# The first gather of two expert layers: four PSUM banks instead of two, and gate products that wait per two channel groups

### What does this kernel compute?

```python
def _moe(x, router_w, router_b, w_gate, w_up, w_down):
    B, T, D = x.shape                                   # D = 1024
    xt = x.reshape(B * T, D)
    s = jax.nn.sigmoid((xt @ router_w).astype(f32))
    sel = s + router_b.astype(f32)
    ...
    _, eidx = lax.top_k(jnp.where(emask, sel, -jnp.inf), TOP_K)
    wts = jnp.take_along_axis(s, eidx, -1)
    wts = wts / wts.sum(-1, keepdims=True)
    gates = jnp.einsum('nk,nke->ne', wts, jax.nn.one_hot(eidx, N_EXPERTS, dtype=f32)).astype(x.dtype)
    y = jnp.zeros_like(xt)
    for e in range(N_EXPERTS):                          # D_EXPERT = 512
        h = jax.nn.silu(xt @ w_gate[e]) * (xt @ w_up[e])
        y = y + gates[:, e:e + 1] * (h @ w_down[e])
    return y.reshape(B, T, D)
```

### Which lines change?

The first gather of a layer writes its four steps into four different banks (0, 1, 4, 5) instead of using banks 0 and 1 twice. Its matmuls go by part: first the four parts that need neither of the two late remainders, for all four steps, then the part with the remainder of tile 2 for all four, then that of tile 1 for all four. No step waits for an eviction any more. The later gathers are as before. The gate products of a pair no longer wait for all eight channel groups of `Xg` at their start, but ahead of each two groups for the eviction of these two.

```diff
+        def gather_bank(q, i):
+
+            return (0, 1, 4, 5)[i] if q % 4 == 0 else i % 2
 ...
-                        m = mm(ps[:, i % 2, o:o + QUAD], XTM[h][t][0:k, P * c:P * c + P],
+                        m = mm(ps[:, gather_bank(q, i), o:o + QUAD], XTM[h][t][0:k, P * c:P * c + P],
                                SelF[q % 2][0:k, t].rearrange("p e s -> p (e s)"), h == t == 0 and c == 2 * i, h == t == 1 and c == 2 * i + 1)
 ...
             def pair(l, n0, j):
                 g, q, o = PAIRS * l + j, (PAIRS * l + j) // 2, 2 * SLOTS * (j % 2)
-                pe.wait_ge(S("xga_ready"), 2 * q + 2)
-                pe.wait_ge(S("xgb_ready"), 2 * q + 2)
                 wait(pe, S("ht_ready"), g)
 ...
                     for c in range(NC):
+                        if k == 0 and c % 2 == 0:
+                            pe.wait_ge(S(("xga_ready", "xgb_ready")[c // 2 % 2]), 2 * q + c // 4 + 1)
 ...
                 pe.wait_ge(S("sel_ready"), 4 * l + 1)
-                for i in range(2):
+                for i in range(4):
                     gather(4 * l, i, PARTS[0:4])
                 pe.wait_ge(S("xtm_lo"), 2 * l + 1)
-                for i in range(2):
+                for i in range(4):
                     gather(4 * l, i, PARTS[4:5])
                 pe.wait_ge(S("xtm_lo"), 2 * l + 2)
-                for i in range(2):
+                for i in range(4):
                     gather(4 * l, i, PARTS[5:6])
-                for i in range(2, 4):
-                    pe.wait_ge(S(("xga_ready", "xgb_ready")[i % 2]), 8 * l + i // 2)
-                    gather(4 * l, i, PARTS)
```

More of the change, by code:

```diff
@@ L1794, in gathered @@
                 for c in (2 * i, 2 * i + 1):
-                    m = f(Xg[q % 2][:, c, :], ps[:, i % 2, QUAD * (c % 2):QUAD * (c % 2) + QUAD], ACT.Identity,
+                    m = f(Xg[q % 2][:, c, :], ps[:, gather_bank(q, i), QUAD * (c % 2):QUAD * (c % 2) + QUAD], ACT.Identity,
                           scale=turn_gb[q // 4][0][:, c:c + 1], bias=turn_gb[q // 4][1][:, c:c + 1])
@@ L2433, in gathered @@
                 for c in (2 * i, 2 * i + 1):
-                    m = tsc(Xg[q % 2][:, c, :], ps[:, i % 2, QUAD * (c % 2):QUAD * (c % 2) + QUAD], turn_gb[q // 4][0][:, c:c + 1],
+                    m = tsc(Xg[q % 2][:, c, :], ps[:, gather_bank(q, i), QUAD * (c % 2):QUAD * (c % 2) + QUAD], turn_gb[q // 4][0][:, c:c + 1],
                             turn_gb[q // 4][1][:, c:c + 1], ALU.mult, ALU.add)
```

### What does the profiler show before the change?

How to read it: one execution, slowest core, us unless ns; L and a number is a source line. 1 busy time by engine, 2 the same in 40 slices (tenths; PEclk the granted TensorE clock), 3 DMA queues, 4 the chain that set the end, 5 groups by cost and what they waited for, 6 DMA issues and landing times.

```text
span 1161.6 us, 23957 instructions
## 1 busy us (share of the span) xinstructions
PE 1047.2 (90%) x10421; PEld 735.0 (63%) x10422; DVE 532.9 (46%) x1043; ACT 360.8 (31%) x730; POOL 70.1 (6%) x101
## 2 busy tenths in 40 slices
PE   3989998899999699999998899999878699999994
PEld 3977997788867554545453799876556444454532
DVE  5856446656676631212123844474445612121225
ACT  3335524443442411011111634463334211111112
POOL 2002010011000000000000112101100000000000
PEclk9999979999999689999999899999979799999997
DMA  9512020013103969999999705453845199999992
GB/s 330 205 49 56 18 68 4 3 40 112 57 37 129 419 244 423 422 422 422 423 423 391 281 1 173 151 208 135 304 171 209 68 412 423 422 423 423 422 410 78
DMA packets 57069, 273.31 MB, mean 235 GB/s; under 512 B 5169, under 2 KB 5690, under 8 KB 32898
## 3 DMA queue, kind: packets, MB, share of 16 engines
q1 hardware_dynamic: 47136, 237.58, 51.0%
q0 software_dynamic: 9200, 33.83, 8.8%
q10 hardware_dynamic: 626, 0.32, 0.1%
HBM read 265.29 MB, written 6.46 MB: 234 GB/s over the span
## 4 chain that ended last, share of the span: by engine, by line
PE 76%; DVE 10%; DMA 6%; ACT 3%; issue 2%; DVEq 1%; SPq 0%; POOLq 0%; ACTq 0%; POOL 0%
PE ps L757 70%; DMA arena<-in_moe_w_up 5%; ACT arena L1597 1%; PE ps L898 1%; PE ps L1469 1%; DVE arena L2074 1%; DMA arena<-in_cache_k 1%; PE ps L1342 1%; DVE arena L2376 1%; PE ps L1177 1%; ACT arena L1600 1%; PE ps L1294 1%; DVE pwr_lo L2080 1%; DMA arena<-in_x_prompt 0%; DVE arena L2212 0%
## 5 line engine op out<-in xcount | busy, mean ns | idle before, releaser
L757 PE MATMUL ps<-arena 64*64 64x64 f32 (+11 forms) x7576 | 589.8, 318 | 41.0 <-DVE arena L2563 10.7
L757 PEld LDWEIGHTS ps<-arena 64*64 64x64 f32 (+4 forms) x7576 | 330.0, 139 | 277.8 <-issue 216.9
L1600 ACT COPY arena<-ps 128x512 f32<-128x512 f32 (+7 forms) x304 | 125.2, 432 | 311.1 <-PE ps L757 160.8
L2458 DVE TENSOR_TENSOR arena<-arena,ps 128x512 f32<-128x512 f32 x16 | 17.4, 1086 | 166.7 <-PE ps L757 166.7
L1597 ACT ACTIVATE arena<-ps,arena 128x256 f32<-128x256 f32 (+4 forms) x98 | 46.1, 502 | 126.7 <-PE ps L757 97.4
L2469 DVE SCALAR_TENSOR_TENSOR yy_lo<-ps,arena,yy_hi 128x512 fp32r<-128x512 f32 x32 | 22.7, 747 | 123.0 <-ACT yy_hi L1597 123.0
L1597 ACT ACTIVATE pw_hi<-arena 128x1024 fp32r<-128x1024 f32 x40 | 42.3, 1059 | 90.1 <-PE ps L757 90.1
L757 PE MATMUL ps<-px_hi,pw_hi 128*128 128x336 f32 x192 | 63.2, 329 | 2.2 <-DVE px_lo L2294 1.2
L757 PE MATMUL ps<-px_lo,pw_hi 128*128 128x336 f32 x192 | 61.5, 321 | 0.0
L757 PE MATMUL ps<-px_hi,pw_lo 128*128 128x336 f32 x192 | 61.3, 319 | 0.0
L1597 ACT ACTIVATE yy_hi<-ps,arena 128x512 fp32r<-128x512 f32 x32 | 20.5, 684 | 106.3 <-PE ps L757 106.3
(11 more groups left out here) (230 smaller groups left out, 1389.9 us busy)
## 6 DMA issues: line engine op xcount, KB each, us to landing
arena<-in_moe_w_gate SPq DMA_DIRECT2D x64, 1024.0 KB, 15.5
arena<-in_moe_w_up SPq DMA_DIRECT2D x64, 1024.0 KB, 18.5
arena<-in_moe_w_down SPq DMA_DIRECT2D x64, 1024.0 KB, 18.8
arena<-in_rwkv_w_rkv SPq DMA_DIRECT2D x6, 2048.0 KB, 19.4
arena<-in_w_kv_shared SPq DMA_DIRECT2D x4, 2048.0 KB, 19.7
arena<-in_cache_k POOLq DMA_DIRECT2D x16, 512.0 KB, 4.7
arena<-in_cache_v POOLq DMA_DIRECT2D x16, 512.0 KB, 6.2
arena<-in_rwkv_w_out SPq DMA_DIRECT2D x2, 2048.0 KB, 10.4
```

Of the source, the lines that this page charges most:

```text
L757: return pe.matmul(out, lhsT, rhs, start=start, stop=stop)
L1600: return act.copy(out, in_)
L2458: tt(HH.rearrange("p (k q) -> p q k", k=NF), HS.rearrange("p (q k) -> p q k", k=NF), bank(3).rearrange("p (q k) -> p q k", k=NF), ALU.mult ...
```

### How fast was the old version?

| | |
|---|---|
| median of 3 runs | 1162.0 us (1160.7 to 1162.48) |
| time of the profiled execution | 1163.61 us, span 1161.6 us |
| granted TensorE clock, mean | 0.952 |
| TensorE (PE) busy | 1047.2 us (90%) |
| VectorE (DVE) busy | 532.9 us (46%) |
| ScalarE (ACT) busy | 360.8 us (31%) |
| HBM read | 265.29 MB, 234 GB/s over the span |
| share of the chain that ended last | PE 76%, DVE 10%, DMA 6%, ACT 3% |

### What did the forecast say?

The prediction took the chain from router through gather and evictions to the first gate products as the bound, with weight transfers hanging on it. 1.7 us in each layer sum to 3.4 us; forecast 1158.4 us, range 1155.0 to 1161.2 us.

### Faster or slower?

Run time stayed within half a per cent, down by 0.31%.

| | before | changed |
|---|---|---|
| median | 1162.41 us (20 runs) | 1158.24 us (20 runs) |
| ratio to before | | 0.9969, 95% interval 0.9955 to 0.9983 |
| profiled execution, span | 1161.6 us | 1159.9 us |
| granted TensorE clock, mean | 0.952 | 0.949 |
| TensorE busy | 1047.2 us | 1043.5 us |

The account below looks back on a forecast made before the run.

Parts of the forecast that it names:

- sum of waits: Both expert layers, router to first gate product: 1.7 us saved in each, 3.4 us in all.
- the first gate product carries the layer: Both expert layers: what the first gate product gains, the layer gains, as TensorE and DMA are full later; 3.4 us.
- The two waits of 0.68 and 1.14 us: Gather, both layers: eviction waits ahead of the second block and behind it go; gate products start 1.7 us earlier.
- The length of the gather: Layer 0: 48 undisturbed matmuls at 0.229 us each take 11.0 us, ending at 409.5 us.
- an unbroken stream brings the clock back sooner: Layer 0 gather: an unbroken stream may bring the granted clock's rise forward, worth up to 2.5 us more.
- The rival, a late rise in layer 1: Layer 1: clock rises as late as in layer 0, costing about 4 us, ending near 1163 us; slower had 0.05.
- The clock as the gain: Gather, rival in the follow-ups: an unbroken gather's earlier clock rise makes the gain, keeping 2 to 3 us; no chance given.

### Why was the prediction right in its sum, and where a step of it missed?

The prediction named 1158.4 us, 3.6 us below the kernel before, of which its sum of waits gave 3.4; 1158.24 us were measured. Most gathers begin with the granted clock at 0.50, and it goes back to 1.00 in their course ("the clock is back" below). The intervals from the first gather matmul to the first gate product, layer 0 and layer 1, carry the explanation:

| kernel | layer 0 | layer 1 | ratio to before |
|---|---|---|---|
| before, first trace | 12.77 | 10.41 | 1 |
| before, second trace | 9.81 | 10.42 | |
| only the waits per two groups | 8.90 | 9.21 | 0.9971 |
| only the four banks and the order | 9.43 | 10.00 | 0.9987 |
| changed, first trace | 8.85 | 8.17 | 0.9969 |
| changed, second trace | 8.38 | 8.81 | |
| before, TensorE busy ahead of the gather | 9.57 | 9.57 | 1.0001 |
| changed, TensorE busy ahead of the gather | 6.38 | 6.43 | 0.9921 |

**The main cause.** TensorE no longer stands still around the gather. Before, it waited 0.68 to 0.88 us for ScalarE to free a bank and 1.14 us for the last eviction; now it waits 0.40 to 0.45 us once. Each break costs another 0.16 to 0.20 us beyond its idle time (six matmuls in a running stream take 0.72 us from start to start and 0.88 us as a group at full clock, 1.28 and 1.48 us at 0.50), and there is one break less. Without the one late clock, the interval was 9.81 to 10.42 us before (mean of three 10.2) and is 8.17 to 8.85 us now (mean of four 8.55): 1.7 us a layer and 3.3 us in all, against 3.6 us (2.0 to 5.2) by the times. The waits per two groups alone take the mean to 9.06 us and the banks alone to 9.72 us; 1.2 and 0.5 us a layer, which add up to the whole. The clock does not make this difference: where it was back 5.3 to 5.7 us behind the first matmul, the interval is 10.41 and 10.42 us before, 9.21 with the waits alone, 10.00 with the banks alone, and 8.81 and 8.85 us with the change, 1.6 us less than before.

**That the first gate product carries the layer: right.** The prediction argued from full TensorE and full DMA behind the first refill, the first transfer of new weights that the gate products let start. From the first refill of layer 1 to the last store it took 233.39 us before and 233.70 us with the change, and 233.56 us in the kernel whose interval was shortest. In layer 0, from the first refill to the first weights of the attention behind it, it took 201.48, 201.46 and 201.28 us in these three. Nothing of a gain ahead of the refill is lost behind it.

**The two waits of 0.68 and 1.14 us: right, with a small wait missed.** The prediction let the first eviction hide behind the gather's end, so that nothing of the two waits was left. Six matmuls of the other banks follow the last one of the first bank. At 0.229 us each, as the prediction had them, they would cover the first two evictions, which take 1.02 us on ScalarE; at full clock they come every 0.12 us, and 0.40 to 0.45 us stay open.

**The length of the gather: wrong.** The prediction had 48 matmuls at 0.229 us, 11.0 us, in layer 0. With the change they ran from 404.20 to 412.65 us, 8.45 us, since the clock was back at full from 410 us. The premise failed, that layer 0 has the low clock through its whole gather: that was read from a single trace. In a second trace of the kernel before it was back 3.5 us behind the first matmul. In eleven of the twelve gathers that began at 0.50, it came back 3.5 to 5.7 us behind the first matmul, and once, in the trace that the prediction had, after 16 us (each worked out from the mean clock of a stretch of 2 us). As the same 11.0 us stood in for both sides of a difference, the sum of waits was hardly touched by it. That the sum is met so closely is in part luck. The 0.229 us are the mean of a block of 24 with its start and its end; in a running stream at 0.50 six matmuls take 1.28 us, so 48 without a break would take about 10.6 and not 11.0 us (an estimate from these rows). This gain of 0.4 us a layer the sum left out, and it left out the wait of 0.40 to 0.45 us that stays.

**That an unbroken stream brings the clock back sooner: not borne out.** With only the waits per two groups changed, the gather is as broken as before, and the clock of layer 0 was back after 4.2 us; in the second trace of the kernel before it was 3.5 us. The unbroken gathers had 4.0 to 5.7 us. What made the one late rise stays open. The Trainium skill, in "TensorE: Matmul & The Clock Gate" under "What's actually happening", says that the clock's changes follow a rhythm of the chip that doesn't start with the kernel, so that the same kernel finds it back at a different matmul each time; the eleven gathers of 3.5 to 5.7 us agree with that in that they differ. The Trainium skill puts the variation there at half a microsecond to either side; in the traces of one and the same kernel it was 3.5 and 16 us, far more, and there the measurement decides.

**The rival, a late rise in layer 1: did not occur.** In the changed kernel it came after 4.0 and 5.4 us there. It could have, in a single execution: one of the twelve gathers that began at 0.50 had it. How often it comes in the executions without a trace isn't shown.

**The clock as the gain: refuted.** With TensorE kept busy ahead of the gather, both kernels have the full clock in it. Then the change is worth 3.2 us a layer instead of 1.7: the waits before are 1.05 us for a remainder of VectorE, 0.88 us for the bank and 1.14 us for the last eviction, and one of 0.40 us is left: 2.7 us. Two breaks less save 0.3 us more in the ends of their last matmuls, and 0.2 us in the first matmul behind each, which takes 0.22 instead of 0.12 us until the next one starts. The full clock alone gave the kernel before nothing that could be measured (1.0001, 0.998 to 1.0022). Its trace says why it is little: 16 to 23 matmuls were slow before, at 0.2135 instead of 0.12 us, 1.5 to 2.2 us a layer; 1.05 us of standing for the remainder came in their place, and the waits for the evictions stayed. The interval is 9.57 us against 10.2 us on the mean, and 1.3 us in two layers lie within the noise of the times.

### What carries over to other kernels?

Where a short stage on TensorE stands alone between two long ones, as the gather between router and gate products here, look first for its standing time and then at its matmuls: give each step a bank of its own, put the parts with late operands last over all banks, and let the consumer wait for pieces. The waits for pieces brought the larger part alone (1.2 of 1.7 us a layer); four banks behind one joint wait lengthened that wait (from 1.14 to 1.64 us) and kept only 0.5 us. The order by late operands was not tried by itself; at full clock the wait of 1.05 us for the remainder is gone with it. And read an interval that holds the clock's rise from more than one trace, or from both layers, before it enters a sum.

### What did the runs show of the hardware that was not expected?

- The same stage of the same kernel took 12.77 us in one trace and 9.81 us in another, mainly by the moment at which the granted clock went from 0.50 to 1.00 (16.0 and 3.5 us behind the first matmul).
- Thirty matmuls of the identity in the router's waits (24 and 6) kept the clock at 1.00 through the gathers of both layers, and with the change took the kernel to 1152.25 us, 0.9921 of before. Without the change they brought nothing that could be measured (1.0001, 0.998 to 1.0022).
- The start of the layer 0 gather lay between 397.46 and 404.20 us in the six traces in which the code ahead of it is the same. That is more than the whole gain, and of the size of the spread between executions of one kernel (1158.28 to 1168.53 us before, 1154.98 to 1162.24 us with the change). Whether all of the spread comes from there was not tried.
